# Gate and up projections of a feed-forward block as seven block products, with the weight sums on GpSimd

## The chip, the cores and the metric

The kernel runs on one core of one Trainium2 chip. The metric is device time in microseconds (us), from which the lower is the better. One launch computes everything; nothing is computed on the host.

## The reference

Two transformer blocks follow each other on 512 tokens of width 1024, all in float32. The first block has two layers (a recurrent mixer, then a stick-breaking attention), each followed by a feed-forward part of inner width 2816. The second block has three attention branches and 16 routed experts. The change touches only the two feed-forward parts of the first block:

```
def _swiglu(h, w_gate, w_up, w_down):
    g = h @ w_gate
    u = h @ w_up
    return (jax.nn.silu(g) * u) @ w_down

for layer in range(2):
    ...
    h = _rmsnorm(x, norm_ffn_g[layer])
    x = x + _swiglu(h, ...)
```

## The kernel before

Activations stand transposed: features on the 128 partitions, 512 tokens along the free axis, so the width 1024 is eight blocks `c`. Every matrix product keeps float32 accuracy with three passes of the faster type fp32r: an operand is split into a high part, rounded, and a low part, the rest, and a product is high x high, low x high and high x low (lines L2241, L2242, L2243, in that order, for each tile of 128 input features).

Weights come by DMA into one of six buffers `RAW`. ScalarE (ACT) writes the high part `WH` (L1386), VectorE (DVE) the low part `WL` (L1712, a subtraction `RAW - WH`, two inputs that both lie in SBUF). `WH` and `WL` are rings of three slots of 128x1024; a unit of weights (one output block of 128 columns, eight tiles) takes one slot, and its split is issued `AHEAD` = 2 units before its product starts. A split waits until the product that used its slot is through.

One list of steps sets the order of every engine: each engine's program walks the same list and issues its own part of a step, so each engine is a queue in that order. TensorE (PE) takes the products.

A feed-forward part has two halves of 11 chunks `i` (`FH` = 11), each chunk 128 inner columns. For a chunk, PE computes gate `g` and up `u` (8 tiles x 3 passes x 512 columns each). DVE multiplies both with `RS`, the reciprocal root of the norm (L1722, PSUM to `G` and `U`), ACT takes silu (L1493), DVE multiplies `U` by it (L1844), and ACT and DVE split the product into `MH` (L1495) and `ML` (L1716). After 11 chunks the eight down products `d` use them, and `X<-X,PS` (L1833) adds them to the residual.

The normed input of the feed-forward part is split without the root: after a block `c` of the residual is complete, ACT writes `HH` (L1414) and the square `SQ` (L1418), DVE writes `HL` (L1752), and GpSimd (POOL) adds up the squares in `SA` (L1372). The first product of a chunk list takes the blocks as they come. These steps are called `high` and `low`; norm 1 is that of layer 0's feed-forward part, norm 3 that of layer 1's. The root follows in `rest`, with a reciprocal on DVE.

Of the kernel before, what the change touches and what calls it, by code (L numbers as in the profile page):

```python
# [27 lines left out]
AHEAD = 2  # L28
NE = 16
# [55 lines left out]
class Order:  # L85


    def __init__(self):
        self.steps, self.units, self.groups = [], [], {}
        self.bank, self.before = {}, {}  # L90
        self.free, self.freed = list(range(8)), {}
        self.rounded, self.parted = set(), set()
# [26 lines left out]
    def tiles(self, key, k0, k1):  # L119
        g, k = self.groups[key], 0  # L120
        for p in g.units:
            a, b = max(k, k0), min(k + p.tiles, k1)
            if a < b:
                if a == k and p.first == 0 and p.u + AHEAD not in self.parted:
                    self.add("split_low" if p.u + AHEAD in self.rounded else "split", p.u + AHEAD)
                self.add("mm", key, a, b)
# [15 lines left out]
    def last(self, key):  # L142
        return "g", *key

# [12 lines left out]
def rglru_order(o):  # L157
# [7 lines left out]
    def gates(n):  # L165
        u = len(o.units)
        o.units.append(("wri", (n,), 8))
        o.add("split", u + AHEAD)
# [25 lines left out]
    def out(c, last):  # L194
        key = ("out", 0, c, "last") if last else ("out", 0, c)
        add_x(o, key, c)
        if last or c > 3:
            o.add("high", 1, c)
            o.add("low", 1, c)
# [130 lines left out]

def ffn_order(o, layer, norm):
    for half in range(2):
        for f in range(FH):
            i = half * FH + f
            o.lin(("g", layer, i), [("wg", (layer, i), 8)], "h", fresh=i == 0)
            o.group(("u", layer, i), [("wu", (layer, i), 8)], "h")
            k = 6 if layer else 4
            o.tiles(("u", layer, i), 0, k)
            if i == 0:
                rest(o, norm - 1)  # L340
            o.tiles(("u", layer, i), k, 8)
            o.add("swiglu", layer, half, f)
            o.release(("g", layer, i), "scaled", "g", layer, i)
            o.release(("u", layer, i), "scaled", "u", layer, i)
        for c in range(DC):
# [4 lines left out]
            if half == 1:  # L350
                o.add("high", norm, c)
                o.add("low", norm, c)


def sb_order(o):
# [93 lines left out]
    o.add("split_low", u)  # L449
    o.awaited = u  # L450


def mixer2_order(o):
# [125 lines left out]
    for j in range(4):  # L579
        u = o.unit("wmkv", (slice(4, 8), slice(None), slice(2 * j, 2 * j + 2)), 8)  # L580
        o.add("split", u + AHEAD)
# [170 lines left out]
    for k in range(DC):  # L752
        us.append(o.unit("w2o", (slice(None), slice(None), k), 8))
        o.add("split", us[k] + AHEAD)
# [225 lines left out]
def whole_order():  # L980
# [7 lines left out]
    experts_order(o, us)  # L988
    return o


def program(nc, I, OUT, plan, stop=None):
    o = whole_order()
    S = {}
    with ExitStack() as ctx:
# [55 lines left out]
        MH, ML, G1, S1, U1 = [None] * 2, [None] * 2, [None] * 2, [None] * 2, [None] * 2  # L1051
        for l in range(2):
# [5 lines left out]
            U1[l] = sb(f"U1{l}", [128, 2, T], F, ph)  # L1058
            ph.close()
# [106 lines left out]
        sa, pool, acc, xnl, back = (signal(n) for n in ("sa", "pool", "acc", "xnl", "back"))  # L1166

# [21 lines left out]
        raw_of = [u % NRAW if u < o.late else (u - o.late) % NLATE for u in range(nu)]  # L1189
        user = [max((v for v in range(u) if raw_of[v] == raw_of[u]), default=None) for u in range(nu)]  # L1190
# [51 lines left out]

        def sp_program(e):
            e.dma_start(V[:, :], I["vec"]).then_inc(*d_vec.did())
            for u, (name, idx, nt) in enumerate(units):
                if u == 2:
                    e.wait_ge(*d_x[2]())
                if user[u] is not None:
                    e.wait_ge(*wlo("u", user[u]))
# [9 lines left out]
                e.dma_start(dst, src).then_inc(*d_raw[raw_of[u]].did(u))  # L1259
# [42 lines left out]
        def pool_program(e):  # L1302
# [60 lines left out]

        def pool_norm(e, n, c):
            e.wait_ge(*sq(n, c))
            if (n, c) == (3, 5):
                e.wait_ge(*wlo("u", o.awaited))
# [13 lines left out]
        def act_split(e, u):  # L1381
            n = units[u][2] * 128
            e.wait_ge(*d_raw[raw_of[u]](u))
            if u >= NSPL:
# [1503 lines left out]
```

## Time and profile before

| | |
|---|---|
| runs | 2109.8, 2109.95, 2111.11 us |
| median | 2109.95 us |
| span of the profiled execution | 2108.2 us |
| PE busy | 2082.8 us, 99% of the span |
| DVE, ACT, POOL busy | 1022.5, 749.7, 143.7 us |

The span runs from the first to the last instruction of the profiled execution; the median of the runs is 1.75 us above it, which is what lies around the span. A busy share is that of the union of an engine's instructions. A matmul's own duration is longer than the distance from its start to the start of the next, since matmuls are pipelined, so PE's cost per matmul is read from starts.

### The profile page before, as it was taken

Reading aid. Unit: us, or ns where it says so; the run is one execution under the profiler, and the core shown is the slowest. Engines: PE = TensorE matmul, PEld = TensorE weight load, DVE = VectorE, ACT = ScalarE, POOL = GpSimd, SP = SyncE. Lnnn points to the kernel's source line nnn. Section 1 sums busy time; section 2 is a strip of 40 time slices with the busy share of each in tenths; the row PEclk is TensorE's granted clock in tenths of the full one; section 3 lists DMA queues with packets and bytes.
Section 4 is the critical chain, followed back from the end, with each engine's and each line's share of the span. In section 5 each row is a group of like instructions: output and inputs, shape, how many; then the busy total and the mean of one; then the engine's idle time right before and its main releaser. Section 6 shows DMA issues by size and latency. Waiting matters only on the chain.

```text
span 2108.2 us, 24868 instructions
## 1 busy us (share of the span) xinstructions
PE 2082.8 (99%) x10137; PEld 1514.3 (72%) x10137; DVE 1022.5 (49%) x1516; ACT 749.7 (36%) x1076; POOL 143.7 (7%) x148
## 2 busy tenths in 40 slices
PE   9999999999999999999999999999999999999998
PEld 7878888888777788888888777777788534444433
DVE  7875433444666664434446656554564312122123
ACT  7774322323455543222333556433333110011012
POOL 0220000001000020000001010162100000000000
PEclk9999999999999999999999999999999999999999
DMA  5233223223211133233233322242236999999996
GB/s 220 76 104 110 86 81 124 98 72 116 76 61 60 61 108 100 72 119 102 76 95 111 115 67 72 60 94 73 68 110 247 392 426 427 427 427 426 427 427 273
DMA packets 89808, 352.09 MB, mean 167 GB/s; under 512 B 9568, under 2 KB 24160, under 8 KB 66144
## 3 DMA queue, kind: packets, MB, share of 16 engines
q1 hardware_dynamic: 84720, 342.48, 43.9%
q0 software_dynamic: 2192, 2.63, 1.0%
q10 hardware_dynamic: 2784, 5.41, 0.7%
q8 instruction: 81, 1.33, 0.3%
q14 instruction: 31, 0.25, 0.0%
HBM read 347.06 MB, written 2.10 MB: 166 GB/s over the span
## 4 chain that ended last, share of the span: by engine, by line
PE 87%; DMA 4%; DVE 4%; ACT 3%; issue 1%; POOL 0%; SPq 0%; ACTq 0%; DVEq 0%; POOLq 0%
PE PS L2241 20%; PE PS L2243 20%; PE PS L2242 20%; PE PS L2648 8%; PE PS L2690 4%; DMA SL<-in_wgu_dram 4%; PE PS L2284 2%; PE PS L2358 1%; PE PS L2632 1%; PE PS L2382 1%; PE PS L2372 1%; PE PS L2633 1%; DVE XC L1779 1%; PE PS L2480 1%; DVE WL L1712 1%
## 5 line engine op out<-in xcount | busy, mean ns | idle before, releaser
L2241 PE MATMUL PS<-HH,WH 128*128 128x512 f32 x1392 | 552.9, 397 | 0.8 <-DVE ACC L1942 0.6
L2243 PE MATMUL PS<-HH,WL 128*128 128x512 f32 x1392 | 542.5, 390 | 0.0
L2242 PE MATMUL PS<-HL,WH 128*128 128x512 f32 x1392 | 541.9, 389 | 0.0
L1712 DVE TENSOR_TENSOR WL<-RAW,WH 128x1024 fp32r<-128x1024 f32 (+4 forms) x302 | 344.1, 1141 | 290.2 <-ACT WH L1386 289.4
L1386 ACT ACTIVATE WH<-RAW 128x1024 fp32r<-128x1024 f32 (+4 forms) x302 | 286.2, 950 | 304.8 <-PE PS L2243 275.9
L2241 PEld LDWEIGHTS PS<-HH,WH 128*128 128x128 f32 x1392 | 261.3, 188 | 65.1 <-issue 10.3
L2243 PEld LDWEIGHTS PS<-HH,WL 128*128 128x128 f32 x1392 | 261.3, 188 | 55.6
L2242 PEld LDWEIGHTS PS<-HL,WH 128*128 128x128 f32 x1392 | 261.5, 188 | 53.2 <-issue 1.0
L2648 PE MATMUL PS<-SL,XS 128*64 128x512 f32 x928 | 220.8, 595 | 5.3 <-DMA SL<-in_wgu_dram 4.5
L2648 PEld LDWEIGHTS PS<-SL,XS 128*64 128x64 f32 x928 | 70.2, 137 | 134.0 <-issue 131.9
L2243 PE MATMUL PS<-MH,WL 128*128 128x512 f32 x352 | 136.9, 389 | 0.0
L2241 PE MATMUL PS<-MH,WH 128*128 128x512 f32 x352 | 136.9, 389 | 0.0
L2242 PE MATMUL PS<-ML,WH 128*128 128x512 f32 x352 | 136.9, 389 | 0.0
L1722 DVE TENSOR_TENSOR U<-PS,RS 128x512 f32<-128x512 f32 x44 | 30.4, 691 | 105.0 <-PE PS L2243 105.0
L1495 ACT ACTIVATE MH<-U 128x512 fp32r<-128x512 f32 x44 | 27.9, 633 | 140.0 <-DVE U L1844 140.0
L1661 ACT ACTIVATE HG<-PS 128x512 f32<-128x512 f32 x8 | 4.8, 596 | 204.1 <-PE PS L2648 204.1
L2242 PEld LDWEIGHTS PS<-ML,WH 128*128 128x128 f32 x352 | 66.1, 188 | 13.7
L2241 PEld LDWEIGHTS PS<-MH,WH 128*128 128x128 f32 x352 | 66.1, 188 | 13.7
L2243 PEld LDWEIGHTS PS<-MH,WL 128*128 128x128 f32 x352 | 66.1, 188 | 13.7
L2178 DVE TENSOR_SCALAR XS<-PS,V 128x256 f32<-128x256 f32 x32 | 17.4, 544 | 115.0 <-PE PS L2633 115.0
L1833 DVE TENSOR_TENSOR X<-X,PS 128x512 f32<-128x512 f32 x56 | 37.8, 684 | 55.9 <-PE PS L2243 55.9
L1369 POOL COPY SA<-SQ 128x512 f32<-128x512 f32 x4 | 2.7, 674 | 840.9 <-ACT SQ L1418 840.9
(376 smaller groups left out, 2734.3 us busy)
## 6 DMA issues: line engine op xcount, KB each, us to landing
SL<-in_wgu_dram SPq DMA_DIRECT2D x115, 1024.0 KB, 20.7
SL<-in_wdn_dram SPq DMA_DIRECT2D x52, 1024.0 KB, 23.2
RAW<-in_w_dram SPq DMA_DIRECT2D x46, 512.0 KB, 3.4
RAW<-in_wg_dram SPq DMA_DIRECT2D x44, 512.0 KB, 3.4
RAW<-in_wu_dram SPq DMA_DIRECT2D x44, 512.0 KB, 3.4
RAW<-in_wd_dram SPq DMA_DIRECT2D x32, 384.0 KB, 3.0
RAW<-in_wqkv_dram SPq DMA_DIRECT2D x24, 512.0 KB, 3.4
RAW<-in_wd_dram SPq DMA_DIRECT2D x32, 320.0 KB, 2.8
```

The lines of the kernel that those rows point to most:

```text
L1386: e.activation(WH[u % NSPL][:, 0:n], RAW[raw_of[u]][:, 0:n], ACT.Copy).then_inc(*whs.did("u", u))
L1495: e.activation(MH[l][:, f, :], U1[l][:, z, :], ACT.Copy).then_inc(*hi.did("m", l, half, f))
L1712: e.tensor_tensor(wl, raw, wh.bitcast(F), ALU.subtract).then_inc(*wlo.did("u", u))
L1722: e.tensor_tensor(dst, src, r, ALU.mult).then_inc(*scaled.did(*event))
L1779: e.scalar_tensor_tensor(out=XC[s][:, :], in0=XB[p][:, 1 + j:T + 1 + j], scalar=vec("cw", 8 * j + c), in1=XC[s][:, :], op0=ALU.mult, op1=A ...
L1833: e.tensor_tensor(X[:, c, :], X[:, c, :], bank(*key), ALU.add).then_inc(*xup.did(*key))
L2241: e.matmul(out, wh[:, w], xh, start=k == 0, stop=False)
L2242: e.matmul(out, wh[:, w], xl, start=False, stop=False)
L2243: m = e.matmul(out, wl[:, w], xh, start=False, stop=k == g.total - 1)
L2284: m = e.transpose(bank(*key)[:, 128 * j:128 * j + 128], src, ident)
L2648: m = e.matmul(bank("h", i, n)[64 * e2:64 * e2 + 64, :], XS[:, k, x0:x0 + 64], SL[slot(l0 + e2)][:, 512 * n:512 * n + 512], start=k == 0, ...
L2690: m = e.matmul(bank("y", i, n)[64 * e2:64 * e2 + 64, :], HT[k // 2][:, 2 * (k % 2) + f, 64 * e2:64 * e2 + 64], SL[slot(l0 + e2)][:, 1024 * ...
```

## The change

The gate and up products of a chunk are written as one 2x2 block product: the weights are cut into input features 0 to 511 and 512 to 1023 and into gate and up (W11 and W12 above, W21 and W22 below), the activations into the same feature halves and into tokens 0 to 255 and 256 to 511. Four output blocks of 128x256 (gate and up for each half of the tokens) then need seven products of four tiles instead of eight, by Strassen's identity in Winograd's form. Four of the seven use the sums of weights T1 = W11 + W12, T3 = W12 + W22, T2 = T3 + W11 and T4 = T2 + W21 (signs lie in the activations and in the layout of the data); the other three use W11, W22 and W21 as they are. The activations used with T1, T2 and T3 are combinations of the halves.

What each engine gets, for one chunk:

- PE: 7 products x 4 tiles x 3 passes of 256 columns, 84 matmuls (`pe_product`), in place of 48 of 512 columns.
- ACT: seven splits of 128x512 for two of 128x1024, and a copy of the first product's PSUM block into `S1` (step `first`).
- DVE: seven low parts of 128x512 for two of 128x1024; five operations that combine PSUM blocks into `G` and `U` (step `outputs`) for the two of L1722; the multiplication and `ML` as before.
- POOL: the four sums (`pool_sum`), and the multiplications of the second gate half and of all of `U` with `RS` (in `outputs`). Before, POOL had nothing to do in a chunk.

The rings `WH` and `WL` are the same memory, cut into six halves (`HALVES`); a split of a chunk's weights takes one half, and is issued as soon as a ring position will be free, five products ahead.

For norms 1 and 3 the steps `differ` (POOL), `combine` (DVE and ACT) and `combine_low` (DVE) make the combined activations `SH` and `SO` from blocks c and c + 4, after each of the blocks 4 to 7.

```diff
@@ class Order
+            while v < len(self.units) and self.pos[v] + self.size(v) <= self.pos[s[1]] + HALVES:
+                self.split(v)
+                v += 1
...
@@ def ffn_order
-            o.lin(("g", layer, i), [("wg", (layer, i), 8)], "h", fresh=i == 0)
-            o.group(("u", layer, i), [("wu", (layer, i), 8)], "h")
...
-            o.add("swiglu", layer, half, f)
+            product(W11)
...
+            else:
+                if f:
+                    outputs(i - 1)
+                product(T1)
+                o.add("first", layer, i)
+                product(T3)
+                if f:
+                    o.add("swiglu", layer, half, f - 1)
+                product(W22)
+                product(W21)
+                product(T2)
+            product(T4)
...
@@ POOL
+                elif kind == "outputs":
...
+                    e.wait_ge(*scaled("c", l, i))
+                    e.tensor_tensor(G, G, RS[:, 256:512], ALU.mult).then_inc(*pool.did("fg", l, i))
+                    e.wait_ge(*scaled("b", l, i))
+                    e.tensor_tensor(U, U, RS[:, :], ALU.mult).then_inc(*pool.did("fu", l, i))
...
+                e.tensor_tensor(W[T1], W[W11], RAW[raw_of["u", l, i]][:, 0:512], ALU.add).then_inc(*wsum.did(l, i, T1))
...
+                e.tensor_tensor(W[T3], RAW[raw_of["u", l, i]][:, 0:512], W[W22], ALU.add).then_inc(*wsum.did(l, i, T3))
...
+                e.wait_ge(*wlo("u", u + W11))
+                e.wait_ge(*wsum(l, i, T3))
+                e.tensor_tensor(W[T2], W[T3], W[W11], ALU.add).then_inc(*wsum.did(l, i, T2))
...
+                e.wait_ge(*wlo("u", u + W21))
+                e.wait_ge(*wsum(l, i, T2))
+                e.tensor_tensor(W[T4], W[T2], W[W21], ALU.add).then_inc(*wsum.did(l, i, T4))
...
@@ PE
+                e.matmul(out, wh[:, w], xh, start=j in (W11, T1, T2) and k == 0, stop=False, skip_group_check=True)
+                e.matmul(out, wh[:, w], xl, start=False, stop=False, skip_group_check=True)
+                m = e.matmul(out, wl[:, w], xh, start=False, stop=k == 3, skip_group_check=True)
```

On DVE, one chunk in the middle of a half reads as follows in the kernel before (two low parts of weights, the two outputs, the product and its low part):

```order
L1712 TENSOR_TENSOR WL0<-RAW0,WH0 128x1024 [waits s_whs]
L1712 TENSOR_TENSOR WL1<-RAW1,WH1 128x1024 [waits s_whs]
L1722 TENSOR_TENSOR G10<-PS,RS 128x512 [waits s_lin]
L1722 TENSOR_TENSOR U10<-PS,RS 128x512 [waits s_lin]
L1844 TENSOR_TENSOR U10<-U10,S10 128x512 [waits s_silu,s_scaled]
L1716 TENSOR_TENSOR ML0<-U10,MH0 128x512 [waits s_hi]
```

After the change the same engine has, for one chunk (L1879 the low parts, L2051 to L2062 the outputs, L2042 the product, L1883 its low part):

```order
L1879 TENSOR_TENSOR WL2<-RAW2,WH2 128x512 [waits s_whs]
L2051 TENSOR_TENSOR U10<-PS,S10 128x256 [waits s_lin,s_kept]
L2053 TENSOR_TENSOR S10<-PS,U10 128x512 [waits s_comb]
L2057 TENSOR_TENSOR G10<-PS,S10 128x256 [waits s_comb]
L2059 TENSOR_TENSOR U10<-PS,S10 128x512
L2062 TENSOR_TENSOR G10<-PS,RS 128x256
L1879 TENSOR_TENSOR WL0<-RAW2,WH0 128x512 [waits s_whs]
L1879 TENSOR_TENSOR WL1<-RAW4,WH1 128x512 [waits s_whs]
L2042 TENSOR_TENSOR U10<-U10,S10 128x512 [waits s_silu,s_pool]
L1883 TENSOR_TENSOR ML0<-U10,MH0 128x512 [waits s_hi]
L1879 TENSOR_TENSOR WL1<-GX,WH1 128x512 [waits s_whs]
L1879 TENSOR_TENSOR WL2<-RAW5,WH2 128x512 [waits s_whs] x2
```

The low parts of one chunk's T2 and T4 and of the next one's W11 now stand around the outputs of the chunk before, and those of T1, T3, W22 and W21 behind `ML`; the fourth of that run is the next row of the same kind.

POOL, which had no row there, has this for each chunk (L1504 is T4, L1494 T1, L1429 and L1431 the multiplications with `RS`, L1496 T3, L1500 T2):

```order
L1504 TENSOR_TENSOR RAW0<-RAW0 128x512 [waits s_wsum,s_wlo]
L1494 TENSOR_TENSOR GX<-RAW2,RAW3 128x512 [waits s_wlo,s_d_raw3,s_d_raw2]
L1429 TENSOR_TENSOR G10<-G10,RS 128x256 [waits s_scaled]
L1431 TENSOR_TENSOR U10<-U10,RS 128x512 [waits s_scaled]
L1496 TENSOR_TENSOR RAW3<-RAW3 128x512
L1500 TENSOR_TENSOR RAW2<-RAW3,RAW2 128x512 [waits s_wsum,s_wlo]
```

All six read two inputs from SBUF (where one name stands, both lie in it).

At norm 1, DVE had between two additions to the residual one `HL` and one `WL`:

```order
L1833 TENSOR_TENSOR X<-X,PS 128x512 [waits s_lin]
L1752 SCALAR_TENSOR_TENSOR HL<-X,V,HH 128x512 [waits s_hi]
L1712 TENSOR_TENSOR WL2<-RAW5,WH2 128x1024 [waits s_whs]
```

and has now, for each of the blocks 4 to 7:

```order
L2032 TENSOR_TENSOR X<-X,PS 128x512 [waits s_lin]
L1930 TENSOR_SCALAR U10<-X,V 128x256 [waits s_xup]
L1932 SCALAR_TENSOR_TENSOR G10<-X,V,U10 128x256 [waits s_comb]
L1935 SCALAR_TENSOR_TENSOR G10<-X,V,G10 128x256 [waits s_comb]
L1938 SCALAR_TENSOR_TENSOR U10<-X,V,G10 128x256 [waits s_comb]
L1920 SCALAR_TENSOR_TENSOR HL<-X,V,HH 128x512 [waits s_hi]
L1944 SCALAR_TENSOR_TENSOR SO0<-S10,V,SH0 128x256 [waits s_hi]
L1948 TENSOR_TENSOR SO0<-G10,SH0 128x512 [waits s_hi]
L1952 TENSOR_TENSOR HL<-U10,HH 128x256 [waits s_hi]
L1879 TENSOR_TENSOR WL2<-RAW5,WH2 128x1024 [waits s_whs]
```

Seven operations have come between, four ahead of `HL` and three behind it.

## Rows read from the trace of the kernel before

**Rows 1.** The page: busy time, share of the span, instructions.

```profile
PE 2082.8 (99%) x10137; PEld 1514.3 (72%) x10137; DVE 1022.5 (49%) x1516; ACT 749.7 (36%) x1076; POOL 143.7 (7%) x148
```

**Rows 2.** Windows: PE, PEld, DVE, ACT, POOL busy us (instructions), clock, DMA share, GB/s.

```profile
168.00:285.00 117.00, 117.00 (x516) 96.54 (x515) 58.00 (x66) 39.34 (x48) 1.33 (x1) 1.00 0.29 93
```

**Rows 3.** Timeline, PE: start, duration, instruction; 14 matmuls of 512 columns.

```profile
300.00 0.39 PE L2242 MATMUL PS<-ML,WH 128*128 128x512 f32 x1
300.00 0.19 PEld L2243 LDWEIGHTS PS<-MH,WL 128*128 128x128 f32 x1
...
302.95 0.39 PE L2243 MATMUL PS<-MH,WL 128*128 128x512 f32 x1
```

**Rows 4.** Timeline, PE: 24 matmuls of 256 columns, first and last.

```profile
1141.23 0.28 PE L2241 MATMUL PS<-YP,WH 128*128 128x256 f32 x1
...
1143.98 0.28 PE L2243 MATMUL PS<-YP,WL 128*128 128x256 f32 x1
```

**Rows 5.** Timeline, POOL and DVE: an addition of two SBUF operands, and 768-wide low parts.

```profile
302.27 0.96 DVE L1712 TENSOR_TENSOR WL<-RAW,WH 128x768 fp32r<-128x768 f32 x1 [0.25 <-ACT WH L1386]
...
1098.87 1.34 POOL L1372 TENSOR_TENSOR SA<-SA,SQ 128x512 f32<-128x512 f32 x1 [6.14 <-ACT SQ L1418]
...
1099.56 1.46 DVE L1712 TENSOR_TENSOR WL<-RAW,WH 128x768 fp32r<-128x768 f32 x1 [0.51 <-ACT WH L1386]
```

**Rows 6.** Timeline, POOL and DVE: POOL issued just behind a DVE low part.

```profile
1405.06 1.23 DVE L1712 TENSOR_TENSOR WL<-RAW,WH 128x1024 fp32r<-128x1024 f32 x1 [1.74 <-ACT WH L1386]
1406.21 0.42 DVE L2046 CUSTOM_DVE_ANT_0 BM<-PS,BM 128x256 f32<-128x256 f32 x1
...
1405.21 2.23 POOL L1349 TENSOR_TENSOR BM<-BI,C 128x512 f32<-128x512 f32 x1 [6.48 <-PE PS L2284]
```

**Rows 7.** Timeline, POOL and DVE: DVE reads PSUM and one SBUF operand meanwhile.

```profile
147.59 1.33 POOL L1372 TENSOR_TENSOR SA<-SA,SQ 128x512 f32<-128x512 f32 x1 [1.49 <-ACT SQ L1418]
...
147.69 0.68 DVE L1833 TENSOR_TENSOR X<-X,PS 128x512 f32<-128x512 f32 x1
```

**Rows 8.** Timeline: POOL operations back to back, and a 512-wide low part with its successor.

```profile
1396.21 1.27 POOL L1362 TENSOR_TENSOR ACC<-ACC,GX 128x512 f32<-128x512 f32 x1 [5.55 <-DVE GX L1942]
1397.44 1.29 POOL L1349 TENSOR_TENSOR BM<-BI,C 128x512 f32<-128x512 f32 x1
...
1394.84 0.69 DVE L1712 TENSOR_TENSOR WL<-RAW,WH 128x512 fp32r<-128x512 f32 x1
1395.45 0.68 DVE L1942 SCALAR_TENSOR_TENSOR GX<-GX,PS 128x512 f32<-128x512 f32 x1
```

**Rows 9.** Groups by line and form: busy us, mean ns; widths other than those above.

```profile
L1357 POOL TENSOR_TENSOR XL<-XF,XH 128x1024 fp32r<-128x1024 f32 x4 | 9.5, 2383 | 118.7 <-ACT XH L1643 110.4 <-ACT XH L1653 8.3
...
L1716 DVE TENSOR_TENSOR YP<-AT,YP 128x256 fp32r<-128x256 f32 x8 | 2.8, 420 | 0.0
...
L2055 DVE TENSOR_SCALAR BM<-BM,SM 128x256 f32<-128x256 f32 x32 | 10.8, 381 | 0.6
...
L1386 ACT ACTIVATE WH<-RAW 128x512 fp32r<-128x512 f32 x26 | 16.1, 619 | 2.9 <-PE PS L2243 2.9
```

**Rows 10.** Timeline, DVE and PE: norm 1's end, and PE's first product after it.

```profile
162.97 0.68 DVE L1833 TENSOR_TENSOR X<-X,PS 128x512 f32<-128x512 f32 x1
...
167.36 0.67 DVE L1833 TENSOR_TENSOR X<-X,PS 128x512 f32<-128x512 f32 x1
168.83 0.75 DVE L1752 SCALAR_TENSOR_TENSOR HL<-X,V,HH 128x512 fp32r<-128x512 f32 x1 [0.79 <-ACT HH L1414]
...
165.61 0.39 PE L2241 MATMUL PS<-HH,WH 128*128 128x512 f32 x1
```

**Rows 11.** Timeline, DVE and PE: the same place of norm 3.

```profile
762.46 1.23 DVE L1712 TENSOR_TENSOR WL<-RAW,WH 128x1024 fp32r<-128x1024 f32 x1 [3.44 <-ACT WH L1386]
...
769.71 0.75 DVE L1752 SCALAR_TENSOR_TENSOR HL<-X,V,HH 128x512 fp32r<-128x512 f32 x1 [0.38 <-ACT HH L1414]
...
766.54 0.39 PE L2241 MATMUL PS<-HH,WH 128*128 128x512 f32 x1
```

More of the change, by code:

```diff
@@ L28 @@
 AHEAD = 2
+HALVES = 2 * NSPL
+W11, T1, T3, W22, W21, T2, T4 = range(7)
 NE = 16
@@ L123, in tiles @@
             if a < b:
-                if a == k and p.first == 0 and p.u + AHEAD not in self.parted:
-                    self.add("split_low" if p.u + AHEAD in self.rounded else "split", p.u + AHEAD)
+                if a == k and p.first == 0:
+                    self.add("ahead", p.u)
                 self.add("mm", key, a, b)
@@ L143, in last, with size, settle, split @@
         return "g", *key
+    def size(self, u):
+        return 1 if self.units[u][0] == "st" else 2
+    def settle(self):
+        self.pos, p = [], 0
+        for u in range(len(self.units)):
+            p += p % self.size(u)
+            self.pos.append(p)
+            p += self.size(u)
+        steps, self.steps, v = self.steps, [], AHEAD
+        for s in steps:
+            if s[0] != "ahead":
+                self.steps.append(s)
+                continue
+            while v < len(self.units) and self.pos[v] + self.size(v) <= self.pos[s[1]] + HALVES:
+                self.split(v)
+                v += 1
+    def split(self, u):
+        name, idx, _ = self.units[u]
+        if name != "st":
+            if u not in self.parted:
+                self.add("split_low" if u in self.rounded else "split", u)
+            return
+        l, i, j = idx
+        if i % FH == 0 and j == W11:
+            self.add("sum", l, i, T1)
+            self.add("sum", l, i, T3)
+        self.add("split", u)
+        if j == T1:
+            self.add("sum", l, i, T2)
+        elif j == W21:
+            self.add("sum", l, i, T4)
+        elif j in (T2, T4) and (i + 1) % FH:
+            self.add("sum", l, i + 1, T1 if j == T2 else T3)
 def step(gen, n=1):
@@ L167, in gates @@
         o.units.append(("wri", (n,), 8))
-        o.add("split", u + AHEAD)
+        o.add("ahead", u)
         for p in range(2):
@@ L328, in add_x, with normal, outputs @@
     o.release(key, "xup", *key)
+def normal(o, n, c):
+    o.add("high", n, c)
+    if n in (1, 3):
+        o.add("differ" if c < 4 else "combine", n, c % 4)
+    o.add("low", n, c)
+    if n in (1, 3) and c > 3:
+        o.add("combine_low", n, c % 4)
 def ffn_order(o, layer, norm):
+    def outputs(i):
+        o.add("outputs", layer, i)
+        for b in "cba":
+            o.release((b, layer, i), "scaled", b, layer, i)
     for half in range(2):
@@ L350, in ffn_order @@
             if half == 1:
-                o.add("high", norm, c)
-                o.add("low", norm, c)
+                normal(o, norm, c)
 def sb_order(o):
@@ L1381, in act_split @@
         def act_split(e, u):
-            n = units[u][2] * 128
-            e.wait_ge(*d_raw[raw_of[u]](u))
-            if u >= NSPL:
-                e.wait_ge(*lin("u", u - NSPL))
-            e.activation(WH[u % NSPL][:, 0:n], RAW[raw_of[u]][:, 0:n], ACT.Copy).then_inc(*whs.did("u", u))
+            name, idx, nt = units[u]
+            n = nt * 128
+            if name != "st":
+                e.wait_ge(*d_raw[raw_of[u]](u))
+            elif idx[2] in (W11, W21, W22):
+                m = ("u" if idx[2] == W22 else "g", *idx[:2])
+                e.wait_ge(*d_raw[raw_of[m]](*m))
+            else:
+                e.wait_ge(*wsum(*idx))
+            for v in held[u]:
+                e.wait_ge(*lin("u", v))
+            e.activation(split_slot(WH, u)[:, 0:n], unscaled(u), ACT.Copy).then_inc(*whs.did("u", u))
         def act_softmax(e, key, P, Sc, k, scale, free):
```

243 lines of the change are left out of this document (199 added, 44 removed).

## The prediction, made before the changed kernel ran

> **What bounds the kernel now.** I read the page's busy line first: PE is busy 2082.8 of 2108.2 us and has twice the work of any other engine [rows 1]. The windows by stage then say how much room the others have where the change acts: in a stretch of chunks PE is busy without a gap, DVE 58.0 of 117 us, ACT 39.3, POOL 1.3, at the full clock [rows 2]. So a chunk costs what PE needs, and what PE saves is gained only as far as the others keep up. I read the prices of the new work from the timeline: PE's from the distance between starts, DVE's and POOL's from places where the two meet.
>
> **PE's saving.** From 300.00 to 302.95 there are 13 steps of 512 columns, 0.227 us each [rows 3]. From 1141.23 to 1143.98 there are 23 steps of 256 columns with a new weight tile each, 0.1196 us each [rows 4]: 0.53 of the long one, so the weight load (0.19 us of its own [rows 3]) overlaps there. A chunk was 48 x 0.227 = 10.89 us and becomes 84 x 0.1196 = 10.04 us. Over 44 chunks that is -37.4 us. It is the most the change can give here.
>
> The Trainium skill, "TensorE: Matmul & The Clock Gate", section "Back-to-back issue gap", speaks against the change: in a stream of loads and matmuls it gives about 81 ns for 128 columns and 131 for 512, so a fixed part that halving does not shrink. An estimate from it, with 98 ns for 256 columns, would be 84 x 98 = 8.2 us against 48 x 131 = 6.3, a loss of 85 us over 44 chunks. This trace's two distances do not agree with it, and the sum goes by them.
>
> **DVE and POOL on one port.** POOL had nothing in a chunk and gets six operations with two SBUF inputs. What do they do to DVE? At 1098.87 POOL starts an addition and is through at 1100.21. DVE's 768-wide low part starts at 1099.56 and takes 1.46 us, where it takes 0.96 alone; it ends at 1101.02, 0.81 us behind POOL's end, which is about its streaming time [rows 5]. So it stood until POOL was through. The other way round, POOL's operation issued at 1405.21, just behind a DVE low part, takes 2.23 us; it ends at 1407.44, 1.23 us after the next DVE instruction starts at 1406.21 [rows 6], its usual length. A DVE operation with one operand in PSUM is not held up: 0.68 us while POOL works [rows 7]. So operations of DVE with two SBUF inputs and those of POOL exclude each other for their whole length. This is the Trainium skill's rule of a shared port pair, an exclusive lock ("SBUF — State Buffer", section "SBUF: two separate sides"); the trace agrees, by the 1.46 and 2.23 us.
>
> Now the sum of what needs that port in one chunk. POOL: five operations of 512 at 1.27 us, as they run back to back or behind DVE [rows 6, 8], 6.35. The 256-wide one has no row; between 1024 at 2.38 [rows 9] and 512 at 1.29 [rows 8] the slope gives 0.75. DVE: seven low parts, the product and `ML`, nine of 512. One follows another after 0.61 us [rows 8]; one that waited for POOL ends 0.55 us behind it (768 took 0.81, less a third for 512). In queue order five stand in a row (T1, T3, W22, W21, T2) and four come between POOL's: 5 x 0.61 + 4 x 0.55 = 5.25. Together 12.35, say 12.4 us a chunk, against PE's 10.04. Bounds: each of the nine at 0.53 gives 11.9; all at 0.69 and POOL's at 1.34 gives 13.7.
>
> Is there idle time in it? I laid the two queues beside each other, from the end of W21's low part at 0. DVE: T2 until 0.6. POOL: T4 until 1.9, T1 until 3.1. Meanwhile DVE's outputs run, on PSUM, 2.6 us (0.42 for 256, 0.69 for 512, some overlapped) until 3.2. Then in turn: T4's low part, G, W11's, U, T3's sum, the product, T2's sum, `ML`, and the four low parts until 12.3. ACT needs 7 x 0.62 + 0.4 + 2 x 0.63 = 6.0 us of it [rows 9] and is ahead each time (`MH` runs beside T2's sum). PE is not in this loop: it does T4 at 5.4, W11 until 8.3, and stands about 2.2 us for T1's low part at 10.5. T4's sum waits for W21's low part, so POOL cannot run ahead; nothing is idle for more than a semaphore's 0.05 us.
>
> How many chunks pay it? In a half's first chunk there are no outputs, so G, U, the product and `ML` are missing (3.2 us): 9.2, PE sets the time. In the last the sums for the next chunk are missing. Nine chunks are left. The ring gives slack once a half: PE-bound, PE starts T1 at 1.4 of the chunk; port-bound, it starts it at 10.5 of the one before, which is -1.8 against the same zero. That is 3.2 us. A half loses 9 x (12.4 - 10.04) - 3.2 = 18.0 us, four halves 72. At a half's end, outputs, U on POOL, product, `MH` and `ML` take 2.2 + 1.3 + 0.7 + 0.65 + 0.7 = 5.6 us, under the ten tiles (10 x 3 x 0.227 = 6.8) ahead of the last chunk in `d`. Covered; 0 to 1 us a half if the queue is late.
>
> **The two norms.** Behind each of blocks 4 to 7 DVE gets 0.38 (scalar) + 5 x 0.45 (two inputs at 256, between 0.42 and 0.48) + 0.69 = 3.3 us [rows 9], and ACT three copies. At norm 1 the additions to the residual followed each other after 4.39 us, with DVE idle 0.79 of them ahead of `HL`, waiting for `HH`, and some more ahead of `WL`; PE is already in the feed-forward part at 165.61 while the last addition starts at 167.36 and `HL` is through at 169.58 [rows 10]. The new work fills the idle time and adds some 2 us (1.5 to 2.5) a block, three blocks ahead of the last addition: it starts at 173.4. Behind it: addition, four operations, `HL`, three operations, 4.8 us: ready at 178.2. PE has W11 and nine tiles to do first, (12 + 27) x 0.12 = 4.7 us, until 170.3. It stands 8 us. At norm 3 DVE works without a pause from 762.46 to 770.46, PE enters at 766.54 [rows 11]. Three blocks of 3.3 us come in there: ready at 780.4, PE at 771.2. It stands 9 us. Together 17; bounds 8 (half hidden) and 26 (POOL's squares and `differ` in the way of it). The root's reciprocal, 3.35 us on DVE, uses no port with POOL and falls in the first chunk, which has room.
>
> DMA loads the same bytes, under a third of its time here [rows 2]. What follows the feed-forward parts is PE-bound, so the difference goes through to the end.
>
> **The sum.** 2108.2 - 37.4 + 72 + 17 = 2159.8 as a span; with the 1.75 us by which the median stands above it, 2161.6 us.
>
> **The rivals.**
> - Faster, PE sets the pace: the queues find an order in which the port is not the limit, for instance since POOL's own part of an operation ahead of its reads needs no port. For it: the port is 12.4 only if nothing overlaps, and handovers cost nothing measurable. Against it: 1.46 and 2.23 us. It decides at a chunk of about 11.0 us: 36 x (P - 10.04) - 13 + 17 - 37.4 = 0. With P at 10.04 no halves are lost: 2109.95 - 37.4 + 17 = 2090. Chance 0.13.
> - The loop has idle time as well: a DVE low part waits for ACT, POOL waits for a low part, in turn. For it: six waits between the engines in a chunk. Each 0.1 us costs 3.6 us; at 13.4 the result is 2162 + 36 = 2198. Chance 0.17.
> - Halving the columns does not halve the time, since a weight load takes 0.19 us [rows 3] and does not overlap as well: 84 x 0.19 = 16 us a chunk, +224 us, 2334. Against it stand 24 matmuls at 0.12 [rows 4]. Chance 0.02. The skill's issue gap above is the milder form.
> - The norms are hidden and the port costs 11.5 a chunk: about no change, 2112. Chance 0.05.
>
> The forecast itself has 0.63: its own range, P from 12.0 to 12.8 and norms from 8 to 26, is 2140 to 2185. For 8 in 10 I go down to 2118 and up to 2202, which leaves out the first rival and the third. A measurement of this kernel can tell about 0.2%, 4 us, from no change. Slower 0.84, same 0.03, faster 0.13.
>
> **What would show it.** In the windows of chunks: PE busy some 80%, DVE and POOL adding to nearly the whole time; PE's waits led by those for DVE's low parts, most at T1, some 70 us; low parts over a microsecond long, each ending 0.55 us behind a POOL operation; nine chunks at 12.4 us. Matmuls of 256 columns 0.12 us apart. PE standing 8 and 9 us at the starts of the feed-forward parts. The prediction is wrong if low parts keep 0.69 us beside POOL's sums, or if PE's gaps stand at other products.

## The result, and the profile after

The changed kernel takes 2179.55 us (2178.96 to 2180.17), the kernel before on the same chip 2110.3 us: a ratio of 1.0328, 95% interval 1.0313 to 1.0343, so 3.3% slower. The forecast was 2162 us. The profiled execution has a span of 2178.4 us against 2108.2.

The page's busy line, as [rows 1]:

```profile
PE 2065.3 (95%) x11721; PEld 1570.6 (72%) x11721; DVE 1298.3 (60%) x1924; ACT 849.5 (39%) x1364; POOL 524.6 (24%) x420
```

PE's busy time fell by 17.5 us only, and its share from 99 to 95%. The windows say where the idle time is; the first is the stretch of [rows 2], the second is half 1 of layer 0:

```profile
168.00:285.00 117.00, 94.98 (x734) 92.72 (x735) 104.37 (x137) 54.19 (x99) 76.26 (x54) 0.93 0.22 73
371.30:496.70 125.40, 112.92 (x925) 111.20 (x924) 114.37 (x146) 57.02 (x106) 86.83 (x61) 1.00 0.26 85
```

In a half away from a norm PE is idle 12.5 of 125.4 us, so it is busy 90% of it and not the forecast 80; DVE is busy 114.4 us and POOL 86.8, at the full clock. In the first stretch PE is idle 22 us, and the granted clock is 0.93. PE's waits in the whole kernel (engine, line, released by: us in total, times, longest):

```profile
PE PS L2490 <- ACT S L1583: 53.7, 37, 2.1
PE PS L2490 <- DVE HL L1952: 17.2, 4, 6.5
PE PS L2490 <- issue: 12.3, 2, 7.1
```

The first is the steady wait, about once a chunk and for ACT's copy of W11's product (`first`), not for a low part. The other two belong to the norms. A wait in which PE is idle is called a stand in what follows. One steady chunk of layer 0 by the timeline, first POOL, then DVE:

```profile
244.12 1.67 POOL L1504 TENSOR_TENSOR RAW<-RAW 128x512 f32<-128x512 f32 x1 [3.03 <-DVE WL L1879]
245.75 1.27 POOL L1494 TENSOR_TENSOR GX<-RAW 128x512 f32<-128x512 f32 x1
246.98 0.73 POOL L1429 TENSOR_TENSOR G<-G,RS 128x256 f32<-128x256 f32 x1
247.67 1.74 POOL L1431 TENSOR_TENSOR U<-U,RS 128x512 f32<-128x512 f32 x1
249.37 1.74 POOL L1496 TENSOR_TENSOR RAW<-RAW 128x512 f32<-128x512 f32 x1
251.25 1.56 POOL L1500 TENSOR_TENSOR RAW<-RAW 128x512 f32<-128x512 f32 x1
255.85 1.67 POOL L1504 TENSOR_TENSOR RAW<-RAW 128x512 f32<-128x512 f32 x1 [3.04 <-DVE WL L1879]
```

```profile
243.36 1.28 DVE L1879 TENSOR_TENSOR WL<-RAW,WH 128x512 fp32r<-128x512 f32 x2
...
247.01 2.95 DVE L1879 TENSOR_TENSOR WL<-RAW,WH 128x512 fp32r<-128x512 f32 x2
249.88 1.78 DVE L2042 TENSOR_TENSOR U<-U,S 128x512 f32<-128x512 f32 x1
252.35 1.02 DVE L1883 TENSOR_TENSOR ML<-U,MH 128x512 fp32r<-128x512 f32 x1 [0.70 <-ACT MH L1662]
253.29 0.68 DVE L1879 TENSOR_TENSOR WL<-GX,WH 128x512 fp32r<-128x512 f32 x1
253.90 2.48 DVE L1879 TENSOR_TENSOR WL<-RAW,WH 128x512 fp32r<-128x512 f32 x4
```

T4's sum starts at 244.12 and again at 255.85: a chunk is 11.73 us. Read DVE's rows by what they take beside POOL and what they take alone. Two low parts take 2.95, alone 1.28: 1.67 more. The product takes 1.78, alone 0.68 [rows 8]: 1.10 more. `ML` takes 1.02, alone 0.69: 0.33 more. So DVE is held up 3.1 us a chunk; its queue without that is 8.6 us, 0.70 of it the wait for ACT's `MH`. T4's and T1's sums hold nothing up: they lie under the outputs, which read PSUM. POOL's rows add up too: its own work is 7.1 us (five of 1.27 and 0.73), 1.6 us it is longer inside its rows, which I read as waiting for the port (0.40, 0.47, 0.47 and 0.29 us over 1.27), and 3.03 us it is idle until W21's low part.

PE's own steps are as forecast; its stand in the chunk is at W22:

```profile
246.87 0.36 PE L2490 MATMUL PS<-HH,WH 128*128 128x256 f32 x1 [1.44 <-ACT S L1583]
```

ACT's queue shows why:

```profile
245.82 0.63 ACT L1533 ACTIVATE WH<-RAW 128x512 fp32r<-128x512 f32 x1 [2.62 <-POOL RAW L1504]
246.36 0.36 ACT L1583 ACTIVATE S<-PS 128x256 f32<-128x256 f32 x1
```

The copy stands behind the split of T4, and that one waits for POOL's sum of T4.

At norm 1 (layer 0's start), PE's stands in the first chunk, and two windows there (the last three numbers are the granted clock, the DMA share and GB/s):

```profile
168.23 0.39 PE L2490 MATMUL PS<-HH,WH 128*128 128x256 f32 x1 [2.10 <-DVE WL L1879]
174.59 0.58 PE L2490 MATMUL PS<-SH,WH 128*128 128x256 f32 x1 [3.94 <-DVE HL L1952]
184.59 0.55 PE L2490 MATMUL PS<-HH,WH 128*128 128x256 f32 x1 [7.06 <-issue]
```

```profile
170.00:180.00 10.00, 3.58 (x18) 3.08 (x16) 9.75 (x17) 6.03 (x13) 2.79 (x2) 0.70 0.01 2
180.00:190.00 10.00, 5.41 (x34) 5.44 (x35) 4.80 (x8) 2.94 (x7) 5.53 (x4) 0.62 0.28 105
```

DVE is full until 182.4. The stand of 7.06 us is named "issue"; PE's next instruction is the first of W21, which needs `kept`, the event of ACT's copy, and that copy ends at 184.48. PE stood 13.1 us in the chunk at norm 1 and 18.5 us at norm 3 (2.88, 6.55, 3.83 and 5.21). And behind the stands of 3.8 us and more its 256-column steps are 0.213 us apart, not 0.12, which is the lower clock (1.2 for 2.4 GHz); 3 us of such steps follow a stand of 2.13 us at 199.91 too. Some 70 slower steps at the two norms cost about 6.5 us, an estimate from these two distances, beside the 31.6 us of stands.

Lengths in us from PE's entry into a half (the end of its step before, so that a first stand counts) to its first tile of `d`:

| kernel | layer 0, half 0 | half 1 | layer 1, half 0 | half 1 |
|---|---|---|---|---|
| before | 120.6 | 119.7 | 120.6 | 119.7 |
| after | 145.4 | 125.5 | 152.7 | 125.5 |

The difference to before is 24.8 + 5.8 + 32.1 + 5.8 = 68.5 of 70.2 us, so all but 1.7 of it lies in these four halves.

### The profile page after: what moved, and what is told of

It reads as the page before. It is cut to its first block, busy times and chain, and to the rows that moved or that the text cites. A ratio compares the mean times of both kernels' runs of the same rounds, so it can differ in the third digit from the quotient of the medians.

```text
span 2178.4 us, 29582 instructions
## 1 busy us (share of the span) xinstructions
PE 2065.3 (95%) x11721; PEld 1570.6 (72%) x11721; DVE 1298.3 (60%) x1924; ACT 849.5 (39%) x1364; POOL 524.6 (24%) x420
## 4 chain that ended last, share of the span: by engine, by line
PE 63%; DVE 23%; issue 4%; ACT 4%; DMA 4%; POOL 0%; ACTq 0%; SPq 0%; DVEq 0%; POOLq 0%
PE PS L2458 12%; PE PS L2460 11%; PE PS L2459 11%; DVE WL L1879 9%; PE PS L2894 8%; PE PS L2936 4%; DMA SL<-in_wgu_dram 4%; DVE U L2042 3%; PE PS L2528 2%; DVE ML L1883 2%; DVE S L2053 1%; ACT MH L1662 1%; DVE U L2059 1%; PE PS L2490 1%; PE PS L2604 1%
## 5 line engine op out<-in xcount | busy, mean ns | idle before, releaser
L1879 DVE TENSOR_TENSOR WL<-RAW,WH 128x512 fp32r<-128x512 f32 (+2 forms) x478 | 474.0, 1018 | 191.5 <-ACT WH L1533 190.6
L1533 ACT ACTIVATE WH<-RAW 128x512 fp32r<-128x512 f32 (+2 forms) x478 | 346.0, 749 | 327.3 <-PE PS L2460 163.3
L2458 PE MATMUL PS<-HH,WH 128*128 128x512 f32 x688 | 278.4, 405 | 1.8 <-issue 0.8
L2490 PE MATMUL PS<-HH,WH 128*128 128x256 f32 x704 | 205.2, 291 | 68.0 <-ACT S L1583 53.7
L2460 PE MATMUL PS<-HH,WL 128*128 128x512 f32 x688 | 268.8, 391 | 0.0
L2459 PE MATMUL PS<-HL,WH 128*128 128x512 f32 x688 | 268.2, 390 | 0.0
L2491 PE MATMUL PS<-HL,WH 128*128 128x256 f32 x704 | 201.1, 286 | 0.0
L2492 PE MATMUL PS<-HH,WL 128*128 128x256 f32 x704 | 201.1, 286 | 0.0
L2490 PE MATMUL PS<-SH,WH 128*128 128x256 f32 x528 | 152.1, 288 | 17.2 <-DVE HL L1952 17.2
L2894 PEld LDWEIGHTS PS<-SL,XS 128*64 128x64 f32 x928 | 70.2, 137 | 132.8 <-issue 130.6
L2491 PE MATMUL PS<-SO,WH 128*128 128x256 f32 x528 | 151.1, 286 | 0.0
```

Of the source, the lines that this page charges most:

```text
L1533: e.activation(split_slot(WH, u)[:, 0:n], unscaled(u), ACT.Copy).then_inc(*whs.did("u", u))
L1879: e.tensor_tensor(wl, unscaled(u), wh.bitcast(F), ALU.subtract).then_inc(*wlo.did("u", u))
L2458: e.matmul(out, wh[:, w], xh, start=k == 0, stop=False)
L2459: e.matmul(out, wh[:, w], xl, start=False, stop=False)
L2460: m = e.matmul(out, wl[:, w], xh, start=False, stop=k == g.total - 1)
L2490: e.matmul(out, wh[:, w], xh, start=j in (W11, T1, T2) and k == 0, stop=False, skip_group_check=True)
```

## The experiments

The theory that I carried over: operations with two SBUF inputs of DVE and of POOL exclude each other, this makes a chunk 11.73 us where PE needs 10.08, and the norms' extra work is in PE's way. Rivals: the chunk is bound by the order in the queues (the copy behind T4's split), by DVE's length alone, or by PE; the norms' cost is the first chunk's order, not the combinations. Each ratio is against the kernel before on the same chip, with its 95% interval.

**1. No weight sums.** The sums are left out: T1 to T4 split plain quarters. Eight columns are added for the event's sake.

```diff
-    e.tensor_tensor(W[T2], W[T3], W[W11], ALU.add)
+    e.tensor_tensor(GX[:, i % 2, 8 * which:8 * which + 8],
+                    RAW[...][:, 0:8], RAW[...][:, 0:8], ALU.add)
...
```

> The four weight sums of a chunk are left out (8 columns each are still added, into a scratch place, so that every wait stays), and the splits of T1 to T4 read weights as they are. This changes the values. Port theory: 4 x 1.24 us of the port's 11.7 us a chunk go, PE's 10.04 us set the pace, a plain half falls from 125.5 to 110.4 us, and the whole to 2179.5 - 4 x 15.1 = 2119 us (2112 to 2126); what is left above 2110 - 37 is the two norms. Rival, DVE's queue by itself is the bound (its nine low parts, outputs and waits without any lock): the sums are POOL's work, so the chunk stays at 11.7 and the time within 5 us of 2179.

Measured: 2113.21 us, ratio 1.0013 (1.0004 to 1.0022). Halves 126.1, 110.9, 134.1, 110.9. In half 1 PE has no gap (371 to 463):

```profile
371.00:463.00 92.00, 92.00 (x769) 92.00 (x768) 82.15 (x127) 49.27 (x89) 32.96 (x51) 1.00 0.29 98
```

A chunk is 10.08 us. So the sums cost a half 1 14.6 us, which makes 58.6 for four such halves, and PE's gain is 8.8 us a half when nothing is in its way. The two first halves became shorter by more, 19.3 and 18.6 us, and are still 15 and 23 us longer than the others.

**2. The copy early.** `first` is issued behind W11, ahead of T1 and T4's split, in a layer's first chunk too.

```diff
                     outputs(i - 1)
+                o.add("first", layer, i)
                 product(T1)
-                o.add("first", layer, i)
...
```

> ACT's copy of the first product's block (step first) is issued ahead of the split of T4, which waits for POOL's sum, instead of behind it. PE stood 53.7 us in 37 waits for this copy. Port theory: the copy is only where PE's lag shows, the chunk stays at 11.7 us; only the slack of a half grows, by 2 to 3 us each, and some 3 us at each norm: 2179.5 - 14 = 2165 us (2160 to 2175). Rival, the wait itself is the bound: its 53.7 us go, 2126 us.

Measured: 2175.65 us, ratio 1.0308 (1.0293 to 1.0324): 4 us came back where 14 were expected, and the time lies just outside the expected range. Half 1 is 125.4 us, against 125.5. PE's first row of waits is now another:

```profile
PE PS L2490 <- DVE WL L1879: 59.6, 36, 4.4
```

The wait moved to the low parts, in nearly the same size. The copy is where the lag shows, not where it arises; the order rival falls for the steady chunk. The slack did grow, in part: in half 1 the first copies are 10.08 and 10.20 us apart (before the edit 8.57 and 12.74), but the chunks behind them are 11.85 us instead of 11.73, which takes it back.

**3. One more POOL addition a chunk**, into a tile of its own.

```diff
                 e.tensor_tensor(W[T2], W[T3], W[W11], ALU.add).then_inc(*wsum.did(l, i, T2))
+                e.wait_ge(*wsum(l, i, T2))
+                e.tensor_tensor(XTR[l][:, :], W[T2], W[T2], ALU.add)
```

> POOL makes one more addition of 512 columns a chunk, into a tile of its own, behind T2's sum, where it stands 3.04 us in each chunk waiting for W21's low part. Port theory: the port is full, so a chunk grows by 1.24 us, 36 full chunks by 45 us: 2224 us (2215 to 2235). Rival, waits in the queues and not the port set the chunk: POOL's idle time takes it, no change within 5 us.

Measured: 2211.82 us, ratio 1.0482 (1.0465 to 1.05). A half 1 is 133.3 us, a chunk 12.58, 0.85 more; 2224 us were expected, at least 2215. POOL's idle 3 us a chunk would take the addition in, and nobody reads its result, so neither POOL's length nor a wait for the sum can make it cost 32 us. The trace shows what does, the low part of T1 beside the addition:

```profile
426.16 1.37 POOL L1503 TENSOR_TENSOR XTR<-RAW 128x512 f32<-128x512 f32 x1
426.55 1.52 DVE L1882 TENSOR_TENSOR WL<-GX,WH 128x512 fp32r<-128x512 f32 x1
```

It takes 1.52 us, alone 0.68: 0.84 more, which is the chunk's 0.85. It is not the addition's whole 1.24, since the addition starts 0.46 us before DVE's `ML` ends, in front of that low part.

**4. The two multiplications by `RS` on DVE** instead of POOL.

```diff
-                    e.tensor_tensor(G, G, RS[:, 256:512], ALU.mult)   # POOL
-                    e.tensor_tensor(U, U, RS[:, :], ALU.mult)         # POOL
+                    e.tensor_tensor(G[:, 256:512], G[:, 256:512], RS[:, 256:512], ALU.mult)   # DVE
+                    e.tensor_tensor(U, U, RS[:, :], ALU.mult)                                 # DVE
```

> The two multiplications with RS (256 and 512 columns) move from POOL to DVE. Port theory: POOL's 0.71 + 1.24 us leave the port, DVE's 0.35 + 0.6 come in: a chunk of 10.7 us, 36 x 1.0 = 36 us less: 2143 us (2135 to 2155). Rival, DVE's length is the bound (it is busy 11.0 of 11.7 us): it gets 0.95 us more a chunk, 2179.5 + 34 = 2213 us.

Measured: 2155.12 us, ratio 1.0213 (1.0197 to 1.0228); a chunk 11.05, a half 1 118.8. DVE has more to do and the kernel is faster by 24 us, where 36 were expected (a chunk of 10.7). DVE's length alone is not the bound.

At norm 1 this run shows the lower clock behind a short stand, after 16 us of full work at the full clock (the clock is the third number from the end of a window):

```profile
150.00:166.00 16.00, 16.00 (x72) 13.01 (x70) 15.20 (x19) 8.70 (x15) 10.06 (x8) 1.00 0.22 66
168.21 0.38 PE L2487 MATMUL PS<-HH,WH 128*128 128x256 f32 x1 [2.09 <-DVE WL L1872]
168.60:171.00 2.40, 2.40 (x13) 2.40 (x13) 2.29 (x5) 1.61 (x3) 1.58 (x2) 0.50 0.00 0
```

The changed kernel's stand at the same place, 2.10 us, is followed by steps of 0.12 us.

**5. No combinations.** The combinations of the normalised input are left out; T1, T2, T3 and W22 read plain halves.

```diff
-    if n in (1, 3):
-        o.add("differ" if c < 4 else "combine", n, c % 4)
     o.add("low", n, c)
-    if n in (1, 3) and c > 3:
-        o.add("combine_low", n, c % 4)
...
```

> The combinations of the normalised input are not made; T1, T2, T3 and W22 read plain halves of HH and HL in their place, so this kernel leaves that part of the computation out. Seven products, weight sums and order stay. If the combinations' 40 or so extra operations on DVE, ACT and POOL hold the norms up and so make the first chunk late, both half 0s fall to the length of a half 1 (125.5 us, before 119.7), and the time is 2110.2 + 4 x 5.85 = 2134 us (2129 to 2142). Rival: the first chunk of a layer is late by itself (seven splits and four sums behind an emptied ring, the copy of T1 behind them); then the waits of 2, 4 and 7 us stay and the time is over 2160 us.

Measured: 2158.67 us, ratio 1.0227 (1.021 to 1.0244). Halves 139.0, 125.5, 138.2, 125.6. The time lies between what the theory (2134) and the rival (over 2160) gave: 21 us of the norms' extra is the combinations, and 26 us stay without them. PE in the first chunk:

```profile
176.82 0.55 PE L2486 MATMUL PS<-HH,WH 128*128 128x256 f32 x1 [5.79 <-issue]
177.17 0.41 PE L2487 MATMUL PS<-HL,WH 128*128 128x256 f32 x1
177.39 0.41 PE L2488 MATMUL PS<-HH,WL 128*128 128x256 f32 x1
```

After 5.8 us of rest the steps are 0.213 us apart until 182.72, where they fall back to 0.12: half of the 2.4 GHz (granted clock 0.50), some 2.6 us lost. A stand of 1.44 us in a chunk does not do that (its second step comes 0.19 us behind, the granted clock of the stretch is 1.00).

**6. No combinations, copy early, sums made.** The combinations are left out, and `first` stands behind W11.

> The combinations are left out as in the run before (T1, T2, T3 and W22 read plain halves), and the copy of W11's product is issued right behind W11 in the queue of ACT. The run without combinations left 13 us in each first half, and its trace shows PE standing 5.8 us in the first chunk for that copy, which is queued behind the split of T4, with the granted clock halved afterwards. If that order is what costs there, both first halves fall by 8 us or so, to 131 us: 2158.7 - 2 x 8.5 = 2142 us (2135 to 2150). Rival: the wait moves to the low parts of T2 and T4, which stand behind POOL's sums and the additions to X, as it did where the combinations were made; then a first half stays over 136 us and the time is 2153 us or more.

Measured: 2154.98 us, ratio 1.0209 (1.0195 to 1.0223). Halves 136.2, 125.5, 136.6, 125.5. My expectation fails: 3.7 us came back, not 17. In place of the 5.79 us PE stands 3.08 us for a low part, at norm 3 4.55 instead of 7.25, and 2.21 and 1.52 us follow there. So the rival holds, the wait moved to the low parts; my reading is that the first chunk starts without a lead, and POOL's sums hold DVE's low parts back at once. The next experiment takes the sums away.

**7. No combinations, no sums, copy early.** Combinations and sums are left out, as in 5 and 1.

> As the run without the combinations, and the weight sums too are left out (eight columns are summed for the waits' sake), and the copy of W11's product is issued right behind W11: what is left is seven products of 256 columns with their splits and outputs. If only the sums and the combinations cost, PE is never late and a chunk takes its 84 x 0.12 = 10.07 us in all four halves: halves of 110.9 us, 2110.2 - 4 x 8.8 = 2075 us (2071 to 2083). Rival: half of 256-column work has a cost of its own at a layer's start or in the norms (more waits, a lower granted clock); then a half 0 stays over 118 us and the time is over 2090 us.

Measured: 2085.25 us, ratio 0.9883 (0.9868 to 0.9898). Halves 115.3, 110.9, 117.3, 110.9. With everything else gone the seven products do pay, 1.2%, but not the expected 2075 us. Of the 10.9 us that stay in the two first halves, 6.4 are two stands for low parts. So the norms' 47 us are, taken away in this order, 21 for the combinations, about 4 for the copy's place (5 against 6), about 11 for the sums in the first chunks (6 against 7) and 11 that remain. In another order the shares can differ: with the combinations in place the sums cost the two first halves together 9 us more than two half 1s (experiment 1).

**8. Seven products in half 1 only.** Half 0 has the form of before and makes the combinations in its chunks 1 to 4. W22's input gets tiles of its own, since half 0 needs the plain `HH` and `HL`.

```diff
...
+            if half == 0:
+                o.lin(("g", layer, i), [("wg", (layer, i), 8)], "h", fresh=i == 0)
+                o.group(("u", layer, i), [("wu", (layer, i), 8)], "h")
...
+                o.add("plain", layer, half, f)
+                if 1 <= f <= 4:
+                    for kind in ("differ", "combine", "combine_low"):
+                        o.add(kind, norm - 1, f - 1)
+                continue
...
```

> Seven products in half 1 of a layer only; half 0 is in the form of before, and makes the combinations in its chunks 1 to 4, where DVE has room. Norm theory: the norm and the first chunk are those of before, half 0 takes 120.6 us again, only the two half 1s cost 5.85 us each: 2110.2 + 11.7 = 2122 us (2117 to 2130). Rival: the combinations cost their 20 us a layer wherever they stand; then half 0 stays at 135 us or over, and the time is over 2145 us.

Measured: 2123.83 us, ratio 1.0063 (1.0048 to 1.0078). Halves 120.6, 125.5, 122.9, 125.5. The same combinations cost nothing in layer 0, where DVE has room; layer 1's first half is 2.3 us longer than before, 1.45 of it in two stands for `HL` at the norm. Against the changed kernel 55.7 us came back: 11.6 are what two plain halves in the new form cost above the old one, and the other 44 are what the new form cost at the norms.

**9. The same with the copy early, `RS` on DVE, `MH` and `ML` behind T1's split.**

> As the last, and in half 1 the copy of W11's product stands right behind W11, the two multiplications by the norm's factor are on DVE instead of POOL, and MH and ML of a chunk stand behind the split of T1, so that DVE does not wait the 0.7 us for ACT. Port theory: a chunk is what DVE and POOL's sums hold the port for, 11.05 (measured with the multiplications on DVE) - 0.7 = 10.35 us, a half 1 112.5 us, below the 119.7 of before, and the time 2110.2 - 2 x 7.2 = 2096 us (2091 to 2108). Rival: the 0.7 us come back as another wait (DVE for POOL's sums, PE for the low parts); a half 1 stays at 118.8 us and the time is 2108 us or more.

Measured: 2107.79 us, ratio 0.9987 (0.9978 to 0.9996), 12 us above the expected 2096. A half 1 is 117.3 us. ACT's copies give the chunks' starts:

```profile
347.61 0.38 ACT L1584 ACTIVATE S<-PS 128x256 f32<-128x256 f32 x1 [0.22 <-PE PS L2522]
357.69 0.39 ACT L1584 ACTIVATE S<-PS 128x256 f32<-128x256 f32 x1 [0.75 <-PE PS L2522]
367.77 0.38 ACT L1584 ACTIVATE S<-PS 128x256 f32<-128x256 f32 x1 [0.75 <-PE PS L2522]
377.85 0.38 ACT L1584 ACTIVATE S<-PS 128x256 f32<-128x256 f32 x1 [0.62 <-PE PS L2522]
388.16 0.36 ACT L1584 ACTIVATE S<-PS 128x256 f32<-128x256 f32 x1
399.17 0.37 ACT L1584 ACTIVATE S<-PS 128x256 f32<-128x256 f32 x1
```

First 10.08 apart, once 10.31, then 11.01 to the end. The rival holds for the steady chunk: 11.01, not 10.35. DVE no longer waits for `MH`, but now T2's sum, which had fallen into that wait, meets T1's low part (the second row); T3's meets the multiplication of `U` by `RS` (the first):

```profile
436.96 1.80 DVE L2091 TENSOR_TENSOR U<-U,RS 128x512 f32<-128x512 f32 x1
...
440.48 1.79 DVE L1891 TENSOR_TENSOR WL<-GX,WH 128x512 fp32r<-128x512 f32 x1
```

Twice 1.1 us held up, and 8.8 us of its own: 11.0. DVE is busy without a gap. The first chunks are faster, I take it, by the lead that the `d` stage leaves in the ring of splits, some 4 us by this run (four chunks at 0.93 us each).

**10. Both forms mixed**: seven products in 15 of 22 chunks, never more than five in a row.

```diff
+OLD = (0, 1, 2, 3, 4, 5, 16)
+SEVEN = [i for i in range(2 * FH) if i not in OLD]
```

> As the run with seven products in half 1 alone and all three relief edits, but seven products in chunks 6 to 10 of half 0 and 0 to 4 and 6 to 10 of half 1, eight products in chunks 0 to 5 of half 0 and 5 of half 1: 15 chunks of 22 a layer. Port theory: a seven-product chunk is 10.08 us for PE and 11.01 us for the shared port, an eight-product chunk 10.88 us for PE and 5.2 us for DVE, and the ring of splits carries some 4 us of lead (in the run before, five chunks were 10.08 us apart after the down stage, then 11.01). With a chunk of the old form after five of the new the lead is made good again, so that PE sets the pace in all: 2110.3 - 2 x 15 x 0.8 = 2086 us, and 2.3 us more for layer 1's first half as measured: 2088 us (2084 to 2096). Rival: the lead is not kept by an eight-product chunk but only by the down stages (the ring holds the same six halves either way), so that the five chunks behind the old one run at 11.01: then 2110.3 + 2.3 - 2 x (0.8 x 5 - 0.13 x 10) = 2107 us.

Measured: 2108.75 us, ratio 0.9990 (0.9981 to 0.9999), a half 1 117.0. My expectation of 2088 fails, the rival's 2107 is near. Five in a row are one too many; the chunk of the old form behind them finds the lead gone. Its 1024-column split stands behind `MH` in ACT's queue, which I take for the cause:

```profile
399.76 0.50 PE L2499 MATMUL PS<-HH,WH 128*128 128x512 f32 x1 [1.79 <-DVE WL L1902]
```

and behind that one chunk of the old form only two chunks start 10.08 us apart, then come 10.5 and 11.0 again: it restores about half of the lead.

**11. The same, four in a row at most**, 12 of 22 chunks.

```diff
-OLD = (0, 1, 2, 3, 4, 5, 16)
+OLD = (0, 1, 2, 3, 4, 5, 10, 15, 20, 21)
```

> As the mixed form before, with eight products in chunks 0 to 5 and 10 of half 0 and in 4, 9 and 10 of half 1: never more than four chunks with seven products in a row, 12 of 22 a layer. In the mixed run five in a row used the lead up (the last stood 0.3 us late, and the old-form chunk behind it 1.8 us), and the five behind it kept 10.08 us only for three. Port theory with the lead of about 4 us at 0.93 us a chunk: four in a row all run at 10.08 us, every old-form chunk restores what it can, and each seven-product chunk is worth 0.8 us: 2110.9 + 2.3 - 2 x 12 x 0.8 = 2094 us (2089 to 2100). Rival: the change of form costs about what a lead gives (splits of 1024 columns behind MH, sums early), as in the mixed run, whatever the lead: 2104 us or more.

Measured: 2098.66 us, ratio 0.9949 (0.9936 to 0.9963): it beats both kernels, with three seven-product chunks a layer fewer. A half 1 is 113.9 us (8 x 10.08 + 3 x 10.88 = 113.3 without any stand):

```profile
346.00:463.00 117.00, 116.81 (x829) 110.24 (x828) 100.47 (x146) 53.09 (x91) 44.49 (x29) 1.00 0.29 98
```

It misses the expected 2094 in the first halves: 119.6 and 122.0 where 117.4 and 119.7 were meant. In each layer 1.5 us of the 2.2 are two stands for a low part, 0.85 at the first change of form and 0.65 in the fourth chunk of the new form. The two stands of 0.7 us for `HL` at layer 1's norm, which experiments 8 to 11 all have and before has not, were in the expected 119.7 already; the change also took out the written-out order of the last `out` unit there, and whether that is their cause was not tried.

## Why the prediction was right, and where its terms were off

**PE's saving: right, a little less.** 84 steps of 0.12 us are 10.08 us a chunk, 10.04 forecast; experiments 1 and 7 have it bare, 8.8 us a half, 35.2 in all for 37.4.

**DVE and POOL on one port: right in kind.** Experiment 3 decides: an addition that fits into POOL's idle time and that nobody reads makes a DVE operation, and the chunk, longer by 0.85 us. Experiments 1 and 4 go the same way, and 4 puts DVE's length alone out; but both shorten POOL's queue as well. The Trainium skill's rule of the shared port pair ("SBUF — State Buffer", section "SBUF: two separate sides") agrees with all three. Its size was off in two ways, which partly made up for each other. The chunk is 11.73 us, not 12.4. POOL's own work came out as reckoned, 7.1 us; DVE's nine operations, which I had at 5.25 us, keep POOL for 4.7 (3.03 idle ahead of T4's sum and 1.63 inside its rows). And the slack of 3.2 us a half was not there: a half lost 14.6 us, about 9 x (11.73 - 10.08) = 14.9. That the copy behind T4's split ties PE to POOL in every chunk is a part of it at most: with the copy early some slack came, but the half stayed as long (experiment 2). 72 us were forecast, 58.6 measured by half 1.

**PE's gap stands at T1: wrong.** It is at W22, by the copy, and the prediction itself had named gaps at other products as a sign that it is wrong. I had laid DVE's and POOL's queues beside each other and not ACT's, though ACT's own order decides when PE gets `kept`. Experiment 2 shows that this changed the place and hardly the size.

**The two norms: the term that was mis-sized.** 8 + 9 = 17 us, at most 26, were forecast; the first halves are 20 and 27 us longer than their plain fellows, 47, or 45 against before, where they were 0.9 us longer each as well. That is far outside the term's own bounds. Four parts were missing or too small. The step "PE has W11 and nine tiles to do first ... It stands 8 us" counts one stand and there are three or four: the last combination, and then the copy again, behind splits that wait for POOL's sums that wait for low parts, in a first chunk that I had called "9.2, PE sets the time". The combinations themselves are 21 us (experiment 5), the sums in the first chunk about 11 (6 and 7). And PE's clock falls to half behind stands, which the forecast had nowhere; it cost about 6.5 us. The row of norm 3 was read too smoothly too: "without a pause" holds a wait of 0.38 us for `HH` in [rows 11].

**The sum.** 2108.2 - 35.2 + 58.6 + 45.3 = 2176.9 against a span of 2178.4, the rest lies outside the four halves; forecast 2159.8. The port term was 13 us too high, PE's saving 2 too high and the norms 28 too low. That the time fell inside the forecast's own range of 2140 to 2185 is in part luck: with the norms' error alone it would have been 2161.6 + 28 = 2190, and the port's error took a good part of that back. What holds is the sign and its main cause, the port.

**The rivals.** Faster, PE setting the pace, is out with the chunk at 11.73. No change, by hidden norms and a chunk of 11.5, is out with both its terms. Idle time in the loop: DVE's 0.70 us ahead of `ML` runs beside T2's sum, as laid out in the forecast, and taking it away left the chunk at 11.01 beside experiment 4's 11.05 (experiment 9, where the copy is early too). Halved columns do take half the time, 0.12 us beside 0.227. So the sustained 81 ns for 128 columns and 131 ns for 512 that the Trainium skill gives ("TensorE: Matmul & The Clock Gate", section "Back-to-back issue gap"), which the prediction set against the change, do not hold for this kernel's matmuls.

Open: of the 11 us that remain at the layers' starts in experiment 7 only the 6.4 us of stands were found, and the cause of the two stands for `HL` at norm 3 was not looked for.

## What to carry to other kernels

Before giving an idle engine new work beside a busy one, lay all queues side by side and mark which operations share a port: here POOL's additions cost DVE nothing under its PSUM reads and 1.1 us where they met an operation on two SBUF inputs. Work that an engine near its limit gets just ahead of the bound engine costs stands, and the lower clock behind them; the same work some chunks later cost nothing in layer 0. A form that saves 0.8 us on the bound engine and overdraws a helper by 0.9 still paid, here 0.5%, when it was mixed with one that lets the helper catch up and no run of it was longer than the lead.

## What the runs showed of the hardware that was not expected

- Behind the steady stands of 1.44 us PE's granted clock stayed at 1.00; behind stands of 3.8 to 7.1 us 256-column steps were 0.213 us apart instead of 0.12 (1.2 for 2.4 GHz), in experiment 5 for 5.9 us. In between, the length did not decide: the clock was 0.50 behind 2.09 us in experiment 4 and behind 3.08 us in experiment 6, while steps stayed at 0.12 us behind 2.10 us in the changed kernel and behind 2.90 us in experiment 7.
- A 256-column step with a new weight tile of its own holds 0.12 us over hundreds of steps, with the loads as busy as the matmuls (92.00 of 92.00 us each in experiment 1).
- A DVE operation of 0.68 us that meets POOL's takes 1.78 to 1.80 us, and four low parts with no POOL operation beside them are at full speed (2.48 us for four); the POOL operation takes 1.56 to 1.74 instead of 1.27 where it starts behind a DVE one.
